# Top-k search of a hybrid encoder step: eight-largest passes for the sample rows, prompt counts shared by two engines, four PSUM banks for pairs 1 to 9

### What does this kernel compute?

```python
def dsa_attend(q, q_idx, w_idx, t_pos, k, v, k_idx, top_k):
    ...
    rel = jax.nn.relu(jnp.einsum('bqhd,bsd->bqhs', q_idx, k_idx))
    score = jnp.einsum('bqhs,bqh->bqs', rel, w_idx).astype(jnp.float32) * IDX_SCALE
    ...
    score = jnp.where(adm[None], score, -jnp.inf)
    _, sel = lax.top_k(score, top_k)
```

### What does the change do?

The sample rows no longer take part in the bit search. Their 132nd largest score comes from 33 instructions on 16x528 tiles: 17 passes that give the eight largest values of a row, and 16 that strike those out in between. Twelve of the 33 stand after the last sample score, six between the prompt scores, and one in each of the first 15 search steps. Sample scores now come before prompt scores. In the first 23 steps VectorE compares the left 512 prompt scores without counting and writes the flags as bf16, ScalarE sums these flags with a copy that accumulates, and VectorE compares and counts the right 512. Pairs 1 to 9 rotate through four PSUM banks, and the jobs before the attention use two job slots in place of three. Steps are placed anew, pair 4's low split on GpSimd waits for a scan of VectorE, and one more pair uses the two early weight buffers.

```diff
+STATE_AT = 5
+SHARED = 23
...
+        if p == 1:
+            ring, banks = 0, (6, 7, 0, 1)
+        if p == ATTEND:
+            ring, banks = 0, (0, 1)
...
-    put(2, 0, *[("score", h, "A") for h in range(2 * NI)])
+    put(1, 1, ("tok", 0, "V"), ("tok", 1, "V"), ("tok", 2, "V"), *[("score", h, "A") for h in range(NI)])
+    put(2, 0, *[("score", NI + h, "A") for h in range(NI)])
...
-    MORE_RAW, MORE_W = ATTEND + 5, ATTEND + 8
-    RAW = [q % 2 if q < MORE_RAW else (2, 3, 0, 1)[(q - MORE_RAW) % 4] for q in range(len(PAIRS))]
+    MORE_RAW, MORE_W = ATTEND + 6, ATTEND + 8
+    RAW = [q % 2 if q < MORE_RAW else (2, 3, MORE_RAW % 2, 1 - MORE_RAW % 2)[(q - MORE_RAW) % 4] for q in range(len(PAIRS))]
...
-    SLOT = [0 if job[0] == "sum" else m % 3 for m, job in enumerate(JOBS)]
+    SLOT = [0 if job[0] == "sum" else m % (2 if m < JOB["L", 0] else 3) for m, job in enumerate(JOBS)]
...
-    SELECT_AFTER = {("job", "score", 2 * NI - 1): 3, ("job", "rows", 0): 5, ("job", "ends", 0): 5, ("job", "prev", 0): 5,
-                    ("job", "dec", 0): 3}
-    SELECT_AFTER.update({("tile", (9 + n) // 2, (9 + n) % 2): 1 for n in range(9)})
-    SELECT_AFTER.update({("tile", 9, 0): 3, ("tile", 9, 1): 3, ("tile", 10, 0): 1, ("job", "U", NTP - 1): 1, ("job", "T", 1): 1})
+    SELECT_AFTER = {("job", "score", 2 * NI - 1): 5, ("job", "rows", 0): 1, ("job", "ends", 0): 5, ("job", "prev", 0): 4,
+                    ("job", "dec", 0): 5, ("tile", 4, 1): 3}
+    SELECT_AFTER.update({("tile", 5 + n // 2, n % 2): (1, 1, 1, 1, 1, 1, 1, 1, 3, 2)[n] for n in range(10)})
+    SELECT_AFTER.update({("tile", 10, 0): 1, ("job", "U", NTP - 1): 1, ("job", "T", 1): 1})
+
+    SAMPLE_AFTER = {("job", "score", NI - 1): 12, ("job", "score", NI): 2, ("job", "score", NI + 1): 2, ("job", "score", NI + 2): 2}
...
+                        if q == 4:
+
+                            pool.wait_ge(scan_ok, 2)
                         split_lo(q)
...
-                    if g < NI:
+                    if g >= NI:
                         for a in range(0, SEQ, 512):
                             last = t_.matmul(o[:, a:a + 512], index_query(h)[:, 0:P], ikw[0:DH, a:a + 512],
                                              start=True, stop=True)
                         return last
-                    if g == NI:
-
-                        pe.wait_ge(c_in, 16 * 6)
-                        pe.wait_ge(ks_ok, 1)
+                    half = half_rows(h)
                     for a, b in ((0, 512), (512, LS)):
-                        last = t_.matmul(o[0:DEC_SEQ, a:b], index_query(h)[:, P:NO], ikS[:, a:b], start=True, stop=True)
+                        last = t_.matmul(o[0:DEC_SEQ, a:b], iq[half, h // 2, P:NO], ikS[half, a:b], start=True, stop=True)
...
+                step = 0
                 for item in ORDER:
                     (tile if item[0] == "tile" else job)(*item[1:])
+                    for _ in range(SELECT_AFTER.get(item, 0)):
+                        step += 1
+                        if step <= SHARED:
+                            act.wait_ge(above_ok, step)
+                            s_.activation(hits_16[:, 0:SEQ // 2], hits_16[:, 0:SEQ // 2], ACT.Copy, accum_out=cnt_a[:])\
+                                .then_inc(cnt_ok, 1)
...
-                TOPS = ((P, tops_p[:], SEQ), (DEC_SEQ, tops_s[:], LS))
                 WANT = (TOPK, TOPK_S)
-                steps = [0]
-
-                def counted(j, limit, op=ALU.is_ge, views=VIEWS):
-                    n, view, cols = views[j]
-                    found = hits if views is VIEWS else hits_16
-                    chain(v.tensor_scalar(found[0:n, j * SEQ:j * SEQ + cols], view, limit, None, op, ALU.add,
+                steps, rounds, SAMPLE_ROUNDS = [0], [0], -(-TOPK_S // 8)
+
+                def counted(j, limit, op=ALU.is_ge, top=False):
+                    n, view, cols = VIEWS[j]
+                    found = hits_16[:] if top else hits[0:n, j * SEQ:j * SEQ + cols]
+                    chain(v.tensor_scalar(found, tops_p[:] if top else view, limit, None, op, ALU.add,
                                           accum_out=cnt[0:n, j:j + 1]))
 
-                def select_begin(js=(0, 1)):
+                def sample_round():
+
+                    n = rounds[0]
+                    if n == 2 * SAMPLE_ROUNDS - 1:
+                        return
+                    if n:
+                        chain.wait()
+                    rounds[0] += 1
+                    src = Ss if n < 2 else left_s
+                    if n % 2 == 0:
+                        chain(v.max(best8[:], src[:]))
+                    else:
+                        chain(v.match_replace(left_s[:], best8[:], src[:], -HUGE))
+
+                def select_begin():
 
                     dve.wait_ge(adm_ok, 1)
-                    for j in js:
-                        counted(j, 0.0)
+                    counted(0, 0.0)
                     chain.wait()
-                    for j in js:
-                        chain(v.tensor_scalar(neg[:, j:j + 1], cnt[:, j:j + 1], float(WANT[j]), -1.0, ALU.is_lt, ALU.mult))
+                    chain(v.tensor_scalar(neg[:], cnt[:, 0:1], float(TOPK), -1.0, ALU.is_lt, ALU.mult))
                     chain.wait()
-                    for j in js:
-                        n, view, cols = VIEWS[j]
-                        chain(v.tensor_scalar(cand[:, j:j + 1], neg[:, j:j + 1], -1 << HALF_BITS, 1 << (N_BITS - 1),
-                                              ALU.bitwise_and, ALU.bitwise_xor))
-                        chain(v.tensor_scalar(neg_low[:, j:j + 1], neg[:, j:j + 1], (1 << HALF_BITS) - 1, None, ALU.bitwise_and))
-                        chain(v.tensor_copy(TOPS[j][1], view.bitcast(BF16).rearrange("p (n two) -> p n two", two=2)[:, :, 1]))
-
-                def select_step(bit, js=(0, 1)):
-
-                    views = TOPS if bit >= HALF_BITS else VIEWS
+                    chain(v.tensor_scalar(cand[:], neg[:], -1 << HALF_BITS, 1 << (N_BITS - 1), ALU.bitwise_and,
+                                          ALU.bitwise_xor))
+                    chain(v.tensor_scalar(neg_low[:], neg[:], (1 << HALF_BITS) - 1, None, ALU.bitwise_and))
+                    chain(v.tensor_copy(tops_p[:], S[:].bitcast(BF16).rearrange("p (n two) -> p n two", two=2)[:, :, 1]))
+
+                def select_step(bit):
+
                     chain.wait()
-                    for j in js:
-                        n = views[j][0]
-                        counted(j, cand[0:n, j:j + 1].bitcast(F32), views=views)
-                    for j in js:
-                        other = (neg_low[:, j:j + 1], ALU.bitwise_xor) if bit == HALF_BITS else (None,)
-                        chain(v.tensor_scalar(flipped[:, j:j + 1], cand[:, j:j + 1], 1 << bit >> 1, other[0], ALU.bitwise_xor,
-                                              *other[1:]))
+                    top, shared = bit >= HALF_BITS, steps[0] < SHARED
+                    if shared:
+                        left, right = slice(0, SEQ // 2), slice(SEQ // 2, SEQ)
+                        view, limit = (tops_p if top else S), cand[:].bitcast(F32)
+                        v.tensor_scalar(hits_16[:, left], view[:, left], limit, None, ALU.is_ge).then_inc(above_ok, 1)
+                        chain(v.tensor_scalar((hits_16 if top else hits)[:, right], view[:, right], limit, None, ALU.is_ge,
+                                              ALU.add, accum_out=cnt[:, 0:1]))
+                    else:
+                        counted(0, cand[:].bitcast(F32), top=top)
+                    other = (neg_low[:], ALU.bitwise_xor) if bit == HALF_BITS else (None,)
+                    chain(v.tensor_scalar(flipped[:], cand[:], 1 << bit >> 1, other[0], ALU.bitwise_xor, *other[1:]))
+                    sample_round()
                     chain.wait()
-                    for j in js:
-                        chain(v.tensor_scalar(lose[:, j:j + 1], cnt[:, j:j + 1], float(WANT[j]), None, ALU.is_lt))
+                    if shared:
+                        dve.wait_ge(cnt_ok, steps[0] + 1)
+                        chain(v.tensor_scalar(lose[:], cnt[:, 0:1], cnt_a[:], float(TOPK), ALU.add, ALU.is_lt))
+                    else:
+                        chain(v.tensor_scalar(lose[:], cnt[:, 0:1], float(TOPK), None, ALU.is_lt))
                     chain.wait()
-                    for j in js:
-                        chain(v.tensor_scalar(cand[:, j:j + 1], lose[:, j:j + 1], bit, flipped[:, j:j + 1],
-                                              ALU.logical_shift_left, ALU.bitwise_xor))
+                    chain(v.tensor_scalar(cand[:], lose[:], bit, flipped[:], ALU.logical_shift_left, ALU.bitwise_xor))
...
+                    limit = best8[:, (TOPK_S - 1) % 8:(TOPK_S - 1) % 8 + 1] if j else cand[:].bitcast(F32)
...
+                    for _ in range(SAMPLE_AFTER.get(item, 0)):
+                        sample_round()
```

(53 more changed lines are left out.)

### What did one profiled run look like?

How to read it: one execution, slowest core, us unless ns; L and a number is a source line. 1 busy time by engine, 2 the same in 40 slices (tenths; PEclk the granted TensorE clock), 3 DMA queues, 4 the chain that set the end, 5 groups by cost and what they waited for, 6 DMA issues and landing times. The chain is left out here.

```text
span 1223.3 us, 23800 instructions; the slowest of 8 cores (1215.3 to 1223.3 us)
## 1 busy us (share of the span) xinstructions
PE 1152.0 (94%) x8850; PEld 1108.1 (91%) x8850; DVE 900.3 (74%) x1622; ACT 579.6 (47%) x1057; POOL 844.7 (69%) x594
## 2 busy tenths in 40 slices
PE   6899999999999999999999997997987998989997
PEld 5899999999999999999999997976876677989997
DVE  5957788878769877777777768668999644865665
ACT  4544544445444534444444454532154644666662
POOL 1589999998996599999999983511136303758872
PEclk9899999999999999999999998999999988999999
DMA  8122232222222122222222231111124107767772
GB/s 245 70 104 104 104 104 105 93 103 82 104 105 104 70 93 85 100 104 104 105 104 104 104 104 46 60 58 66 35 88 143 35 5 246 259 211 255 262 256 77
DMA packets 23651, 140.94 MB, mean 115 GB/s; under 512 B 3198, under 2 KB 4558, under 8 KB 8434
## 3 DMA queue, kind: packets, MB, share of 16 engines
q1 hardware_dynamic: 23538, 139.43, 33.2%
HBM read 137.55 MB, written 1.65 MB: 114 GB/s over the span
## 5 line engine op out<-in xcount | busy, mean ns | idle before, releaser
L574 POOL TENSOR_TENSOR f1w_lo<-f1raw,f1w_hi 128x512 fp32r<-128x512 f32 x224 | 324.4, 1448 | 61.4 <-ACT f1w_hi L453 45.3
L272 PE MATMUL f1ps<-f1xs_lo,f1w_hi 128*128 128x260 f32 x1248 | 354.6, 284 | 5.4 <-DVE f1ev L638 4.2
L274 PE MATMUL f1ps<-f1xs_hi,f1w_hi 128*128 128x260 f32 x1248 | 353.4, 283 | 0.0
L273 PE MATMUL f1ps<-f1xs_hi,f1w_lo 128*128 128x260 f32 x1248 | 352.9, 283 | 0.0
L1232 POOL TENSOR_TENSOR w_lo<-raw,w_hi 128x1024 fp32r<-128x1024 f32 (+2 forms) x77 | 195.6, 2550 | 207.0 <-ACT w_hi L1601 207.0
L574 POOL TENSOR_TENSOR f1w_lo<-f1ts,f1w_hi 128x512 fp32r<-128x512 f32 x160 | 231.0, 1444 | 42.0 <-ACT f1w_hi L453 31.4
L272 PEld LDWEIGHTS f1ps<-f1xs_lo,f1w_hi 128*128 128x128 f32 x1248 | 235.7, 189 | 6.5 <-issue 4.6
L274 PEld LDWEIGHTS f1ps<-f1xs_hi,f1w_hi 128*128 128x128 f32 x1248 | 235.9, 189 | 0.0
L273 PEld LDWEIGHTS f1ps<-f1xs_hi,f1w_lo 128*128 128x128 f32 x1248 | 235.9, 189 | 0.0
L272 PE MATMUL f1ps<-f1h_lo,f1w_hi 128*128 128x260 f32 x704 | 200.7, 285 | 5.1 <-DVE xT L650 5.0
L273 PE MATMUL f1ps<-f1h_hi,f1w_lo 128*128 128x260 f32 x704 | 199.6, 284 | 0.0
(11 more groups left out here) (345 smaller groups left out, 2158.4 us busy)
## 6 DMA issues: line engine op xcount, KB each, us to landing
raw<-in_w_stream SPq DMA_DIRECT2D x48, 1024.0 KB, 5.3
f1raw<-in_w_up SPq DMA_DIRECT2D x44, 1024.0 KB, 5.7
f1raw<-in_w_down SPq DMA_DIRECT2D x22, 1024.0 KB, 5.7
raw<-in_w_down SPq DMA_DIRECT2D x8, 896.0 KB, 5.3
xT<-in_x SPq DMA_DIRECT2D x16, 260.0 KB, 10.8
raw<-in_w_down SPq DMA_DIRECT2D x4, 1024.0 KB, 6.2
out_y<-x_own SPq DMA_DIRECT2D x4, 144.0 KB
out_kv<-kvT SPq DMA_DIRECT2D x1, 520.0 KB
```

Source lines behind the costliest of these rows:

```text
L272: nc.tensor.matmul(out, w_hi, x_lo, start=first, stop=False)
L273: nc.tensor.matmul(out, w_lo, x_hi, start=False, stop=False)
L274: return nc.tensor.matmul(out, w_hi, x_hi, start=False, stop=final)
L574: nc.gpsimd.tensor_tensor(slot(w_lo, j), source(j), slot(w_hi, j).bitcast(F32), ALU.subtract)\
```

### What were the times without the change?

| | before |
|---|---|
| time, median of 3 runs | 1227.28 us (1225.43 to 1297.17) |
| profiled execution, its time | 1225.31 us |
| its span, slowest core | 1223.3 us |
| TensorE busy | 1152.0 us (94%) |
| VectorE busy | 900.3 us (74%) |
| ScalarE busy | 579.6 us (47%) |
| GpSimd busy | 844.7 us (69%) |
| chain that ended last: TensorE, VectorE | 22%, 12% of the span |
| in it: the counts of the search | 5% of the span |

### What was expected?

VectorE was taken to set the pace in the search, its chain shortening by about 18 us, with the gain capped by TensorE's idle time of about 15 us. Most of that gave 1212 us, 8 times in 10 between 1201 and 1223.

### What happened to the run time?

Run time went up by 0.69%.

The kernel became slower: 1235.88 us, median of 5 runs (1233.78 to 1323.78), against 1227.28 us before. The ratio is 1.0069, 95% interval 1.0048 to 1.0089. The profiled execution took 1235.77 us, its slowest core spans 1233.6 us, and every core lost: spans of 1224.6 to 1233.6 us, at mean granted clocks of 0.963 to 0.971; before, the spans were 1215.3 to 1223.3 us and the mean clocks 0.974 to 0.979.

A forecast was written before the change was run, and what follows sets the result against it.

The forecast's parts named there:

- VectorE's search sets the pace: Between 840 and 940 us: VectorE busy over 19 of every 20 us, while TensorE waits for banks freed only between search steps.
- the 18 us that the forecast took off VectorE's chain: Search on VectorE: savings of 8, 5 and 7 us, less 2 us added in the opening; up to 4 us for passes.
- A pass was priced: First 15 shared steps: a 16x528 pass costs the sample count's 0.75 us, so each step saves about 0.35 us, 5 together.
- The price of a shared step: The 8 shared steps without a pass: 1.8 us each in place of 2.74 us, saving 7 us together.
- 1.7 had been forecast: The 8 steps not shared: no sample count and halved small work leave about 1.7 us each, saving some 8 us.
- four banks let TensorE run ahead: During the search steps: TensorE regains most of about 15 us idle in three windows, and later stages move forward.
- the up to 4 us forecast for those passes: Six passes between the prompt scores, ahead of the search, lengthen VectorE's chain by up to 4 us.
- The forecast's rival: ScalarE reaches its counts late, 2 us of waiting in each of 23 steps: about 1258 us; slower by over 2% given 0.05.

### Why was the prediction wrong?

The forecast was 1212 us, a gain of 15 us; the kernel took 1235.88 us, 0.69% longer than before.

The main cause: the part that removes work did shorten the time, and the two parts that were to help it took back more than it gave. With the eight-largest passes in their new order and placement, but no sharing with ScalarE, two banks and three job slots, the ratio to the kernel before was 0.9919 (0.9844 to 0.9994), and the shortest span of a core was 1199.3 us against 1214.6 us, 15 us less. With the sharing added that span was 1219.5 us, with the four banks and two slots added 1212.2 us, with both 1224.6 us.

**That VectorE's search sets the pace, and that the passes relieve it: right, but the 18 us that the forecast took off VectorE's chain did not come.** A pass was priced at the 0.75 us of the sample count that it replaces; the two kinds take 0.70 and 0.76 us (680 ns and the 79 ns load of the eight values ahead of it). Without sharing and with two banks the search, from its first to its last step, took 94.6 us in place of 107.2 us on core 0. The end of that chain is the prompt's mask. In the changed kernel the search took 100.1 us on that core and began 6.1 us later, and the mask's last pass started at 942.9 to 948.9 us on the eight cores, before at 943.0 to 945.6 us. Behind the last step, too, 4.4 us were lost (16.0 us up to that pass on core 0, before 11.6): the closing count starts 2.5 us behind the start of the step's last instruction, where before it was 0.3 us, and the mask's select takes 1.9 us longer beside GpSimd. The kernel without sharing and with two banks has this loss as well (16.3 us), so neither the sharing nor the banks bring it; it comes with the new order and placements.

**The price of a shared step: right as a number, wrong as a gain.** The forecast gave 1.8 us for a step that shares its count with ScalarE and has no pass; it takes 1.84. But the same step on VectorE alone takes 1.83 us, where 1.7 had been forecast, so the sharing itself gains nothing there. Half a count costs 740 ns, not half of 1271, and the compare of the other half (about 485 ns) and a longer last sum (214 ns, where the unshared one takes 153) use up the rest. With a pass in the step, sharing saves about 0.2 us. The Trainium skill, in "VectorE: DVE Perf Modes", section on the TRN2 errata, says that such operations pay a fixed cost per instruction, so that splitting one tile pays it twice; the trace agrees: 512 more scores add 1275 - 740 = 535 ns, which leaves about 205 ns per count that do not shrink.

**That four banks let TensorE run ahead and win back most of its 15 us of idle time: this is the step that failed first.** The waits for banks that VectorE empties did go. But on core 2 before they were only 9.3 of those 15 us; 3.2 of the 4.0 us in the window at 920 us were a wait for GpSimd's low weight part, and the changed kernel has that wait too (3.0 us). And the banks were taken from the jobs, which went from three slots to two, a line of the diff that the forecast gave no term in its sum. The first attention product shares a slot with the job that VectorE releases only behind the prompt's mask, and TensorE stands for 6.0 us in front of it; the decay job waits 5.5 us. Put on the kernel before by itself, this part raised the time by 1.22%. With only the first attention product moved to the third slot the ratio of the changed kernel fell from 1.0069 to 1.0000 (0.9960 to 1.0040). The search also starts later: its first step ends at 830.3 us on core 0, before at 824.2 (824.2 to 826.8 on the eight cores). With two banks and three slots restored it ended at 825.4 to 827.4 us on the four cores with a granted clock of 0.973 or more, with the same six passes between the prompt scores; so the up to 4 us forecast for those passes were about 1 us, and most of the delay came only where the new order of the scores met two slots.

**That sharing, if it hurts, hurts through late counts: wrong way round.** The forecast's rival had ScalarE late for its counts behind evictions and weight splits, and gave that 1258 us as an unlikely end. VectorE waited only 0.2 us in all for a count. It is the evictions that come late behind counts, since ScalarE takes its work in order and each count must wait for VectorE's flags: 41.1 us of its time went by in that wait. TensorE then waits for a slot or a bank: 5.1 us at one place in the changed kernel, and 16.3 us with two banks and three slots, where the search took 108.5 us with sharing and 94.6 us without. With no step shared, and four banks and two slots kept, the ratio fell from 1.0069 to 1.0013 (0.9978 to 1.0048); the two kernels run level until 894 us and part by 6.2 us behind that place.

**The clock.** After the 6.0 us wait the four matmuls of the first attention product take 3.78 us, against 1.88 us before the change: the granted clock is 0.50 from 948 to 956 us (core 0), the lower of the two levels, 1.2 in place of 2.4 GHz. Between 940 and 960 us its mean there is 0.73, before 0.91, and over the whole span the cores' means are 0.963 to 0.971, before 0.974 to 0.979. So this idle stretch cost more than its length. The Trainium skill says in "TensorE: Matmul & The Clock Gate", Part 1, that activity is what releases the throttle; the rows agree, as the slow products stand right behind the idle time.

What stays open is the exact sum: the kernel with no sharing, four banks and the first attention product in the third slot gave no ratio, and the interval of the kernel with the passes, no sharing and two banks, 0.9844 to 0.9994, is wide. In that kernel the passes were not timed apart from the new order, placements and weight buffers.

### What carries over to other kernels?

Before a second engine is given half of a short operation, price the half by a row of that size and ask what stands behind it in the other engine's order: here the half saved 0.0 to 0.2 us per step and held up evictions for 5 us. When buffers are moved from one use to another, list which pairs of users now share one and which engine frees it, above all across a long wait such as the end of a search. Parts of a change that pay for each other (banks that cover the evictions, which the counts delay) should be timed one by one: here the part that only took work away was the gain.

### What did the runs show of the hardware?

VectorE's work on operands in SBUF took longer beside a weight split of GpSimd. The mask's last select (128x1024, two tiles and a threshold) took 1287 ns on core 0 before, when the split had ended, and 3177 ns after, where the split ran beside it. On all eight cores it was 1283 to 1287 ns before, and 1283 to 1285 ns with the four banks and two slots put on the kernel before; it was 3173 to 3227 ns in every kernel with the new placements. The timeline of the changed kernel, core 0, GpSimd and then VectorE:

```profile
937.44 7.62 POOL L1241 TENSOR_TENSOR w_lo<-raw,w_hi 128x1024 fp32r<-128x1024 f32 x2
```

```profile
942.97 3.18 DVE L2094 SCALAR_TENSOR_TENSOR S<-S,sel_cand,rel 128x1024 f32<-128x1024 f32 x1
```

GpSimd took longer too: two such halves take about 4.7 us elsewhere and 7.62 us here. A 128x8 scaling (`gws`) took 1529 ns during a split and 172 ns without one. The Trainium skill, "SBUF — State Buffer", section "Who interferes with whom", tells of a port pair that these two engines share: while VectorE works in a mode with two ports, whichever of them issues first holds the pair for its whole instruction, and the other is blocked. The small scaling, which started 0.86 us into a split of 2.36 us and ended with it, agrees. In the kernel with the passes, no sharing and two banks the same select took 3191 ns, so by an estimate from these rows some 1.9 us more (3.19 - 1.29) lie there.
